# Order of scores, products of values, transposes and filling pieces in the paired steps of two attention loops

### What does this kernel compute?

```python
def sliding_window_sink_attn(q, k, v, pos, q_g, k_g, sinks):      # 8 heads of 64, 2 key heads
    ...
    s = jnp.einsum('bnqhgd,bnkhd->bnhgqk', qb, kband).astype(jnp.float32) * scale
    s = jnp.where(mask[None, :, None, None], s, NEG_INF)
    ...
    p = jax.nn.softmax(jnp.concatenate([s, sink], axis=-1), axis=-1)[..., :-1]
    o = jnp.einsum('bnhgqk,bnkhd->bnqhgd', p.astype(v.dtype), vband)

def dsa_attention(q, k, v, qi, ki, wi):                           # 8 heads of 64, 1 key head
    ...
        _, sel = lax.top_k(score, topk)
        ...
        logits = jnp.einsum('bqhd,bqkd->bqhk', qb, k_sel).astype(jnp.float32) * (HEAD_DIM ** -0.5)
        logits = jnp.where(valid[:, :, None, :], logits, -jnp.inf)
        p = jax.nn.softmax(logits, axis=-1).astype(v.dtype)
        return jnp.einsum('bqhk,bqkd->bqhd', p, v_sel)

def hybrid_layer(...):
    ...
    a_out = dsa_attention(q, k, v, qi, ki, wi)
    ...
    u = causal_dwconv(u, conv_b_w, conv_b_b)                      # 31 taps
    b_out = jax.nn.silu(layernorm(u, ln_b_g, ln_b_b))
    x = x + jnp.concatenate([a_out, b_out], axis=-1) @ w_out
```

### Which lines change?

In steps without a pair, the order stays. In steps in which a pair is scored or multiplied with its values, the loop with `first=8` now runs the first filling piece, the scores, the products of values, the transposes, and the other filling pieces; the loop with `first=0` runs the transposes, the first filling piece, the products of values, the scores, and the other filling pieces. The instructions are the same; only TensorE's order changes. The other engines' programs are not touched.

```diff
--- before.py
+++ after.py
@@ -939,27 +939,45 @@
                     for last in lasts:
                         o_done.inc(last)
 
+                def transposes(i):
+
+                    nk, _, score, *_ = jobs[i - 2]
+                    U = len(score)
+                    att["p"] += 1
+                    pe.wait_ge(p_ready.sem, att["p"])
+                    o = take_bank("a")
+                    pbuf = bufs["att"][0][:, (att["p"] - 1) % 4]
+                    for s in range(nk // P):
+                        for u_ in range(U):
+                            last = nc.tensor.transpose(o[:, (U * s + u_) * P:(U * s + u_ + 1) * P],
+                                                       pbuf[:, u_ * nk + s * P:u_ * nk + (s + 1) * P], con("ident"))
+                    a_done.inc(last)
+
                 for i in range(n + 3):
-                    ready = weighed_in(i, n, first)
-                    scores(scored_in(i, n, first))
-                    fill(work, fills(i)[0])
-                    if len(ready) == 2 and first:
+                    ready, scored = weighed_in(i, n, first), scored_in(i, n, first)
+                    in_pairs = len(ready) == 2 or len(scored) == 2
+                    transposed_now = 2 <= i <= n + 1
+                    if not in_pairs:
+                        scores(scored)
+                        fill(work, fills(i)[0])
+                        if transposed_now:
+                            transposes(i)
+                        fill(work, fills(i)[1])
                         weighed(ready)
-                    if 2 <= i <= n + 1:
-                        nk, _, score, *_ = jobs[i - 2]
-                        U = len(score)
-                        att["p"] += 1
-                        pe.wait_ge(p_ready.sem, att["p"])
-                        o = take_bank("a")
-                        pbuf = bufs["att"][0][:, (att["p"] - 1) % 4]
-                        for s in range(nk // P):
-                            for u_ in range(U):
-                                last = nc.tensor.transpose(o[:, (U * s + u_) * P:(U * s + u_ + 1) * P],
-                                                           pbuf[:, u_ * nk + s * P:u_ * nk + (s + 1) * P], con("ident"))
-                        a_done.inc(last)
-                    fill(work, fills(i)[1])
-                    if len(ready) == 1 or ready and not first:
+                    elif first:
+                        fill(work, fills(i)[0])
+                        scores(scored)
                         weighed(ready)
+                        if transposed_now:
+                            transposes(i)
+                        fill(work, fills(i)[1])
+                    else:
+                        if transposed_now:
+                            transposes(i)
+                        fill(work, fills(i)[0])
+                        weighed(ready)
+                        scores(scored)
+                        fill(work, fills(i)[1])
                     fill(work, fills(i)[2])
                     for f in inject.get(i, ()):
                         f()
```

### Where does the old version spend its time?

One profiled execution on the slowest core, in us unless ns is written; L12 is line 12 of the kernel. 1 busy time (PEld: TensorE's weight loads), 2 busy tenths in 40 slices (PEclk: granted clock), 3 DMA queues, 4 the chain that ended last, 5 costly groups with the idle time before them and its releaser, 6 DMA issues.

```text
span 1590.2 us, 24140 instructions
## 1 busy us (share of the span) xinstructions
PE 1555.2 (98%) x9302; PEld 1107.3 (70%) x9302; DVE 1083.1 (68%) x2124; ACT 422.9 (27%) x823; POOL 137.0 (9%) x127
## 2 busy tenths in 40 slices
PE   7999999999999999999999999999999999999997
PEld 7885544456666766858544666478867888888886
DVE  5975857965545554767779895666668788876453
ACT  3345374531111110410255665202101001000001
POOL 0020020040000110000058200000000000000000
PEclk9999999999999999999999999999999999999999
DMA  7122111111111112232221221221122222223231
GB/s 271 67 80 80 54 53 53 54 54 47 49 42 41 55 42 74 80 132 80 81 65 67 93 80 67 80 80 54 52 82 80 80 83 104 80 80 102 84 93 67
DMA packets 48722, 121.63 MB, mean 76 GB/s; under 512 B 5408, under 2 KB 19488, under 8 KB 48352
## 3 DMA queue, kind: packets, MB, share of 16 engines
q1 hardware_dynamic: 47520, 116.41, 21.6%
q10 hardware_dynamic: 864, 2.37, 0.4%
q0 software_dynamic: 224, 1.31, 0.2%
HBM read 117.98 MB, written 2.10 MB: 76 GB/s over the span
## 4 chain that ended last, share of the span: by engine, by line
PE 83%; DVE 13%; ACT 2%; issue 1%; DMA 1%; POOL 0%; DVEq 0%; SPq 0%; ACTq 0%; POOLq 0%
PE bank L621 15%; PE bank L767 7%; PE opair L1378 4%; PE vpair L1378 4%; PE bank L1378 3%; PE apair L1378 3%; PE vpair L651 3%; PE opair L651 3%; DVE arena L1977 2%; PE opair L1407 2%; PE vpair L1407 2%; DVE arena L1968 2%; PE vpair L701 2%; PE apair L651 2%; DVE arena L2686 2%; PE bank L1407 2%
## 5 line engine op out<-in xcount | busy, mean ns | idle before, releaser
L621 PE MATMUL bank<-h,ring 128*128 128x512 f32 x560 | 254.2, 596 | 0.8 <-ACTq L1527 0.8
L621 PEld LDWEIGHTS bank<-h,ring 128*128 128x128 f32 x560 | 102.8, 190 | 115.7 <-issue 111.4
L1968 DVE TENSOR_TENSOR arena<-ring 128x512 f32<-128x512 f32 (+2 forms) x148 | 90.5, 611 | 70.3 <-DMA ring<-weights 47.7
L621 PE MATMUL bank<-arena,ring 128*128 128x512 f32 (+1 forms) x320 | 122.4, 520 | 2.1 <-ACT arena L1531 2.1
L1977 DVE SCALAR_TENSOR_TENSOR arena<-arena,cols 128x512 f32<-128x512 f32 (+1 forms) x129 | 94.9, 735 | 4.6
L621 PEld LDWEIGHTS bank<-arena,ring 128*128 128x128 f32 x320 | 56.9, 189 | 44.3 <-issue 37.4
L1968 DVE TENSOR_TENSOR arena<-arena,vpair 128x256 f32<-128x256 f32 x47 | 19.8, 421 | 71.2 <-PE vpair L1093 48.9
L2968 POOL TENSOR_TENSOR arena<-arena 128x512 f32<-128x512 f32 x47 | 61.6, 1311 | 10.5 <-ACT arena L1827 6.9
L2973 POOL TENSOR_TENSOR h<-h,sq 128x512 f32<-128x512 f32 x2 | 2.5, 1268 | 696.5 <-ACT sq L1937 696.4
L1968 DVE TENSOR_TENSOR arena<-arena 128x256 f32<-128x256 f32 (+1 forms) x114 | 57.6, 505 | 6.0 <-PE bank L978 2.2
L767 PE MATMUL bank<-x,arena 128*128 128x256 f32 x192 | 53.5, 401 | 0.0
(11 more groups left out here) (392 smaller groups left out, 3221.8 us busy)
## 6 DMA issues: line engine op xcount, KB each, us to landing
ring<-weights SPq DMA_DIRECT2D x169, 512.0 KB, 3.6
ring<-weights SPq DMA_DIRECT2D x36, 256.0 KB, 2.9
ring<-weights SPq DMA_DIRECT2D x68, 128.0 KB, 2.3
x<-xt SPq DMA_DIRECT2D x8, 512.0 KB, 7.8
ring<-weights SPq DMA_DIRECT2D x40, 64.0 KB, 2.0
out<-h SPq DMA_DIRECT2D x8, 256.0 KB, 2.7
cst<-cst_in ACTq DMA_DIRECT2D x1, 1056.0 KB, 9.7
arena<-mem2t POOLq DMA_DIRECT2D x1, 1024.0 KB, 5.1
```

What stands on the lines that cost most here:

```text
L621: last = mm(o[:, 0:n], weight(), src, start=c == 0, stop=c == len(srcs) - 1)
L1968: do(V.tensor_tensor(out, a, b, op), sig)
```

### What were the times without the change?

| | before |
|---|---|
| time, median of 3 runs | 1591.51 us (1591.24 to 1592.09) |
| profiled execution | span 1590.2 us |
| TensorE (PE) busy | 1555.2 us, 98% |
| VectorE (DVE) busy | 1083.1 us, 68% |
| ScalarE (ACT) busy | 422.9 us, 27% |
| GpSimd (POOL) busy | 137.0 us, 9% |
| chain that ended last | PE 83%, DVE 13%, ACT 2% |

### What was predicted before the run?

The prediction took TensorE to bound the window loop and pace the late sparse loop, with VectorE's taps pacing its middle. It summed -1.5 + 2 + 1.5 = +2 us to 1593.5 us, likeliest between 1588.5 and 1598.5 us.

### Faster or slower?

Change in run time: +0.54%.

| | before | after |
|---|---|---|
| time, median | 1591.38 us | 1600.27 us |
| ratio to before | | 1.0054, 95% interval 1.004 to 1.0069 |
| span of the profiled execution | 1590.2 us | 1598.7 us |
| first maximum of the sparse loop on VectorE | 883.41 us | 883.51 us |
| last product of values of the sparse loop ends (next line starts) | 978.31 us | 986.64 us |

The change costs 8.9 us by the medians. Between the last two lines of the table the sparse loop takes 8.2 us more. Up to that loop the two traces are 0.1 us apart, and behind it the difference stays (8.5 us between the spans).

What follows compares the result with a forecast made beforehand.

Steps and rivals of the forecast that it cites:

- the loop of one period: Late sparse loop: scores behind the preceding pair's transposes close a loop of about 8.1 us, against 7.67 us before.
- the gain foretold for the window loop: Window loop: six steps hold both groups and nothing but TensorE is near its limit, which gives -1.5 us.
- A step with joined groups: Any step with scores and products: joining them avoids changes between whole and split array, saving about 0.25 us per step.
- That costs 8.1 - 7.67 us for four pairs, 2 us: Late sparse loop: a period of 8.1 us against 7.67 us, for four pairs of 512 keys, adds 2 us.
- The start costs 1.5 us: Sparse loop's start: VectorE gets its first pairs later, then taps load it without a gap, so some 1.5 us stay.
- In the middle the taps set the pace and nothing changes: Middle of the sparse loop: VectorE's taps set the pace, so the change is zero.
- The stated way to the other side: VectorE and ScalarE latency stays hidden behind filling pieces, all sixteen steps with both groups save; time about 1588.5 us.

### Why was the prediction wrong?

The prediction was 1593.5 us, between 1588.5 and 1598.5 us; measured were 1600.27 us. The direction was right, and so was the loop of one period through VectorE and ScalarE; the size was not, +8.9 us against +2 us, and the gain foretold for the window loop did not come.

The main cause: in the sparse loop the scores of a pair now stand behind the transposes and the products of earlier pairs, and those wait for ScalarE. VectorE, which works there almost without a gap because it carries the convolution's taps, waits 8.5 us for scores where it waited none. With the new order in the window loop alone the kernel took 1591.73 us against 1591.68 us. With scores and products of the sparse loop changing places, so that the scores no longer wait for the products, it took 1594.84 us.

- **A step with joined groups (scores and products back to back) saves 0.25 us.** Nearly: 0.19 us in the window loop. It is only what a filling piece between two split groups pays (1.92 us from start to start, 305.70 to 307.62, against 1.72 us elsewhere). The products directly behind the scores still take 1.01 us from start to start, as they did behind a filling piece; changing from rows in halves to columns in halves is no cheaper than coming from the whole array. The Trainium skill, TensorEngine Tiling (Array Packing), section Tiling Modes, Key Properties, says that a change of tiling mode drains TensorE; the trace fits this, since the change from one split to the other is not free either, but it shows the price and not the drain.
- **The window loop gains 1.5 us, since TensorE is busy for nearly all of it and nothing else is near its limit.** This step failed. TensorE did get 1.67 us ahead, but that this is near 1.5 us is partly luck: it entered the loop 0.3 us behind, 0.94 us came from a wait for VectorE that fell away, and joining gave some 0.2 us in five of the six steps and nothing in one. It then waited 0.76 and 0.70 us and lost it all. At the end of that loop VectorE is busy for 23.98 of 26 us (296 to 322 us, before). For a TensorE that is ahead its pace is the one that counts: the chain that ended last, after, runs through VectorE up to 314.71 us and then through ScalarE to 320.41 us. The window order alone gave 0.0 us. The busy share of the whole loop (88.61 of 122 us for VectorE) hid its last part.
- **The new order closes a loop of one period, about 8.1 us for pairs of 512 keys.** Right, and measured as 8.46 us. It goes from the maxima over 4.4 us to the scaled result, and 1.5 us later, behind one more exponential, to the copy that the products need. The last 2.6 us are products, scores and the way between engines. The filling piece counts for nothing in it: without it the period was 8.46 us too. Without the products in it the period was 7.2 to 7.5 us.
- **That costs 8.1 - 7.67 us for four pairs, 2 us** (1.7 us by these figures). This is the term that missed most. It charges the longer period and leaves out the lead of the scores. Before, VectorE took up the pairs of 512 keys every 6.96 us (944.92, 951.88, 958.84, 965.81 us), feeding on a lead of the scores that fell from 4.99 us (939.93 to 944.92) to 2.76 us (963.05 to 965.81) but outlasted the loop. The new order does away with the lead and lets VectorE wait 1.23, 1.21, 1.54 and 1.54 us, 5.5 us in all. TensorE shows the same loss. Before, it had no wait between the transposes at 942.53 us and those at 975.74 us, so its pace was rightly the one to compare with; from these transposes (945.58 us after) to the end of the loop it needed 35.8 us before and 41.1 us after. Of these 5.3 us, 2.8 us are more waits (3.7 against 0.9 us). Most of the rest are the scores of one pair (1.06 us) and one filling piece (0.86 us), which TensorE had done ahead of these transposes before. With the transposes alone moved ahead of the scores just this part was left, and the kernel took 1593.60 us, 1.9 us over before.
- **The start costs 1.5 us.** Right in kind, too small: VectorE's waits for scores at the second, third and fifth pair are 0.86, 1.41 and 0.73 us, 3.0 us in all.
- **In the middle the taps set the pace and nothing changes.** Right: 8.27 us from pair to pair before and after (930.16 to 938.43, and 933.21 to 941.48).

With the sizes measured the sum is 0.0 us for the window loop, 3.0 us for the start and 5.3 us for the rest, 8.3 us, and the sparse loop ends 8.3 us later (986.64 against 978.31). VectorE's waits alone, 3.0 + 5.5 = 8.5 us, come to the difference of the two spans (1598.7 - 1590.2), but this is partly luck. Before, the last scaled result was ready at 970.20 us, 1.3 us ahead of its transposes at 971.49 us, and this slack went first; in return the loop takes 1.1 us more from these transposes to its end (7.96 against 6.82 us), for the most part by a filling piece that now stands behind them. The stated way to the other side, in which the latency stays hidden, did not occur.

Left open: what the rest of the 1.4 us is when the sparse loop too has the joined groups with the scores first (1593.06 us). VectorE waits for scores there once, for 0.6 us, and the stretch at the lower clock is not the cause: VectorE was 0.56 us later than before ahead of it and 0.55 us later behind it.

### What carries over to other kernels?

In a software-pipelined loop, the place of an instruction in its engine's queue decides on what it waits for: put behind a product that needs results of the period before, the first instruction of the pipeline closes a loop of one period, and its length, to be followed through every engine's queue, is the new pace. Compare it with the pace of the busiest other engine as well as with that of the engine reordered. Look how much lead that other engine has been living on, and how much work the reordered engine did ahead while it waited: the new order can take away both. Keep the instruction that starts the others' work ahead of those that wait for them.

### What did the runs show of the hardware?

The granted clock of TensorE fell to its lower level for some 3 to 4 us in the traces of three of the reordered kernels: the one with the scores ahead of the products and the transposes last, the one with the taps behind the reciprocal, and the one without the filling piece between transposes and products. In the first of them it was at 0.75 and 0.50 (912 to 914 and 914 to 916 us) behind a stretch of 4 us in which TensorE was busy for 1.98 us and idle for 2.02 us at a time. But in the changed kernel with scores and products changing places TensorE was as idle (1.98 us busy from 908 to 912 us, one idle time of 2.02 us), and the clock stayed at 1.00. The traces do not show beforehand when it falls. In the first of the three kernels the fall cost nothing that can be seen: 12 instructions of filling took 3.98 us in it against 2.76 us elsewhere, but VectorE set the pace there, and its pairs came no later for it.
